# The modulation sums of a two-part transformer kernel given out anew over three stages, and the first two attention steps taken into the value stage

### What does this kernel compute?

```python
def first_block(x, c, ctx, c_ctx, w_ada, b_ada, ...):
    silu_c, silu_cc = jax.nn.silu(c), jax.nn.silu(c_ctx)
    for l in range(DEPTH):                                  # DEPTH = 2
        mod_x = (silu_c @ w_ada[l] + b_ada[l])[:, None, :]  # w_ada[l]: 1024 x 6144
        mod_c = (silu_cc @ w_ada[l] + b_ada[l])[None, None, :]
        ...                                                 # each split in six: shift, scale, gate, twice
        hx = modulate(rms_norm(x, g_norm1[l]), sh1_x, sc1_x)
        ...                                                 # q, k, v of 16 heads for x and ctx: h @ w_in[l]
        ...                                                 # three kinds of attention, softmax in each
        x = x + gt1_x * (jnp.concatenate([oa, ob, oc], axis=-1) @ w_out[l])
        hx2 = modulate(rms_norm(x, g_norm2[l]), sh2_x, sc2_x)
        x = x + gt2_x * conv_ffn(hx2, w_up[l], conv_w[l], conv_b[l], w_down[l])
        ...                                                 # layer 0: the same for ctx
    return x

def conv_ffn(h, w_up, conv_w, conv_b, w_down):
    ug = dwconv3(h @ w_up, conv_w, conv_b)
    u, g = jnp.split(ug, 2, axis=-1)
    return (jax.nn.silu(g) * u) @ w_down

def reference(...):
    x = first_block(...)
    return second_block(x, ...)                             # two more layers of another kind
```

### What does the change do?

It has two parts.

**Sums.** The 48 sums are given out anew: 3 in out0 (steps 2, 4 and 6), 28 in up0, 17 in down0. In up0 the first turn, which is written out, has one at each of its four steps; turns 1 to 8 have one at steps 1, 2 and 3; turns 9 and 10 have none, as before. A sum at an even step stands directly behind that step's eviction; at odd steps it stays behind the Silu. In down0 steps 0 to 4 have one, and then two steps of every three. `SUM_EARLY` becomes 31. POOL's instructions stay as they are but for the chunk at which the buffers change.

**Attention.** In layer 0 step 1's scores, maximum and exponentials move into the value stage as well: PE makes them in the middle of it, in banks 2 and 3, once the first three value tiles are evicted; ACT makes the exponentials behind the last eviction and ahead of the table load. In layer 1, where they were already there, ACT's exponentials of step 1 move from the middle of the value stage to behind its last eviction. The first scores behind the value stage wait for four tiles only, and the fifth is waited for by step 2 (layer 0) or 3 (layer 1). What work is done stays the same in both parts.

```diff
--- before.py
+++ after.py
@@ -48,8 +48,9 @@
 ADA_FIRST = 2 * KT
 EARLY = 3
 RAW_AT = 8
-SUM_OUT, SUM_UP = 7, 18
-SUM_EARLY = SUM_OUT + SUM_UP
+SUM_OUT, SUM_UP = 3, 18
+SUM_EARLY = SUM_OUT + 3 * SUM_UP // 2 + 1
+SUM_DOWN = [j for j in range(24) if j % 3 < 2 or j == 2]
 DOWN_PARTS = (8, 8, 6)
 TILES2 = ((0, 16), (16, 128), (144, 128))
 GLA_LEVELS = 7
@@ -526,8 +527,8 @@
                 p = PAIRS[idx]
                 self.p, self.idx, self.qt, self.diff, self.m = p, idx, qt, p >= 6, m
                 self.n, self.g, self.bank = n, PAIR_STEPS[0] * l + n, 6 + idx % 2
-                self.early = n <= l
-                self.scores = 4 + 2 * n if self.early else 2 * (n % 2)
+                self.early = n <= 1
+                self.scores = 4 if n == 0 else 6 if l and n == 1 else 2 * (n % 2)
                 self.nk, self.k0 = (T1, 0) if qt < 2 else (TC, TX)
                 self.opens, self.closes = m == 0, p < 6 or m == 1
                 self.first, self.last = qt == 0 and m == 0, ends
@@ -901,8 +902,10 @@
             def pair_attention(l):
                 def scores(st):
 
-                    if st.n >= 4 or st.n + l == 3:
+                    if st.n >= 4 - (l == 0):
                         pe.wait_ge(pair_exp, st.g - 1)
+                    if st.n == 2 + l:
+                        pe.wait_ge(*after_tile(S[f"v{l}"], 4))
                     b = st.scores
                     for qi, ki in ((0, 0), (0, 1), (1, 0)):
                         for c in range(2):
@@ -949,6 +952,8 @@
                         pe.wait_ge(qk_low, N_HEADT * l + 6)
                         pe.wait_ge(roped, N_ROPE * (l + 1))
                         pe.wait_ge(head_ln, N_HEADT * (l + 1))
+                    for t in range(3 * i * (1 - l)):
+                        pe.wait_ge(*after_tile(S[f"v{l}"], t))
                     scores(run[i])
 
                 yield early
@@ -1047,7 +1052,7 @@
                             rotated(N_HEADT - 1)
                     if i == 1 and t == 3:
                         early(0)
-                    if l == 1 and i == 2 and t == 0:
+                    if i == 2 and t == 1 - l:
                         early(1)
 
                 if l == 1:
@@ -1074,7 +1079,7 @@
                     pe.wait_ge(ada_row_ready, ADA_GROUPS)
                     turn_rows(7, ADA_GROUPS - 1, ada_rows)
 
-                for t in range(5):
+                for t in range(4):
                     pe.wait_ge(*after_tile(S[f"v{l}"], t))
                 pe.wait_ge(qk_low, N_HEADT * (l + 1))
                 pe.wait_ge(swap_ready, 64 * (l + 1))
@@ -1622,9 +1627,8 @@
                         head_root(N_HEADT - 1)
                     if i < 2:
                         head_high(N_HEADT - 2 + i)
-                    if i == 1:
-                        for st in pair_steps(l)[:l + 1]:
-                            exps(st)
+                    if i >= 1:
+                        exps(pair_steps(l)[i - 1])
 
                 act.preload_act_table_set("natural_log_exp_and_others")
                 for i in range(N_HEADT):
@@ -1670,8 +1674,8 @@
                         for v in range(2):
                             act.wait_ge(c_turned, v + 1)
                             act.activation(c_wide[:, v, :], ps[:, 4 + 2 * v, :], ACT.Copy).then_inc(c_wide_ready, 1)
-                    if l == 0 and s.j:
-                        sum_products(s.j - 1, products_a)
+                    if l == 0 and s.j in (2, 4, 6):
+                        sum_products(s.j // 2 - 1, products_a)
                 act.wait_ge(*after_tile(S[f"out{l}"], KT - 1))
                 square(n, KT - 1)
                 root(n)
@@ -1701,8 +1705,8 @@
                             round_act(s.k // 2 + 1, pair - 1)
                         act.wait_ge(conv_done, p0 + pair + 1)
                         act.activation(conv[:, r, 1, 0:tq], conv[:, r, 1, 0:tq], ACT.Silu).then_inc(silu_ready, 1)
-                        if l == 0 and not (isinstance(pair, int) and pair >= SUM_UP):
-                            sum_products(pair + SUM_OUT, products_a)
+                    if l == 0 and not (isinstance(s.j, int) and s.j >= 2 * SUM_UP) and (s.k or isinstance(s.i, int)):
+                        sum_products(s.i * 3 + (s.k + SUM_OUT), products_a)
                 round_act(FT - 1, FT - 1)
                 st = S[f"down{l}"]
                 act.preload_act_table_set("natural_log_exp_and_others")
@@ -1717,8 +1721,8 @@
                             gained(norms["pre_ffn1", 0], t)
                         else:
                             square(norms["n1", 1], t)
-                    if l == 0 and s.j < NADA - SUM_EARLY:
-                        sum_products(SUM_EARLY + s.j, products_b)
+                    if l == 0 and s.j in SUM_DOWN:
+                        sum_products(SUM_EARLY + SUM_DOWN.index(s.j), products_b)
 
 
             split(S["up1_0"], Step(0, 0, RING))
@@ -2336,7 +2340,7 @@
                 rest_rows(13)
                 split(st, Step(0, 2, RING))
                 head_low(N_HEADT - 1)
-                for first in pair_steps(l)[:l + 1]:
+                for first in pair_steps(l)[:2]:
                     largest(first)
                 split(st, Step(0, 3, RING))
                 rest_rows(15)
```

### What does the profiler show before the change?

One profiled execution on the slowest core, in us unless ns is written; L12 is line 12 of the kernel. 1 busy time (PEld: TensorE's weight loads), 2 busy tenths in 40 slices (PEclk: granted clock), 3 DMA queues, 4 the chain that ended last, 5 costly groups with the idle time before them and its releaser, 6 DMA issues.

```text
span 2472.5 us, 46933 instructions
## 1 busy us (share of the span) xinstructions
PE 2346.7 (95%) x17349; PEld 2129.3 (86%) x17349; DVE 1530.2 (62%) x2405; ACT 1316.3 (53%) x2439; POOL 408.2 (17%) x348
## 2 busy tenths in 40 slices
PE   7999989999887999999999999999999999998998
PEld 5786768888665878999999888999999998898998
DVE  5436586666555555885665774676556647666764
ACT  4536556665555464655444646454454445555553
POOL 1214465652882031000000000000000000000000
PEclk9999989999998999999999999999999998999999
DMA  7750133434443302556555432445545563344654
GB/s 298 225 171 10 35 127 133 145 139 121 143 152 116 95 26 81 176 173 183 168 173 170 146 107 99 154 162 178 174 134 188 168 183 107 103 156 143 194 178 130
DMA packets 101200, 356.43 MB, mean 144 GB/s; under 512 B 11344, under 2 KB 13040, under 8 KB 101072
## 3 DMA queue, kind: packets, MB, share of 16 engines
q1 hardware_dynamic: 86704, 304.45, 38.2%
q0 software_dynamic: 14368, 50.24, 6.2%
HBM read 352.55 MB, written 1.05 MB: 143 GB/s over the span
## 4 chain that ended last, share of the span: by engine, by line
PE 76%; DVE 9%; POOL 5%; issue 4%; ACT 4%; DMA 1%; DVEq 1%; ACTq 0%; SPq 0%; POOLq 0%
PE ps L783 19%; PE ps L785 19%; PE ps L784 19%; POOL products_b L744 4%; DVE wl L1796 3%; PE ps L800 2%; PE ps L801 2%; PE ps L804 2%; PE ps L923 2%; PE ps L938 2%; PE ps L909 2%; ACT wh L1321 1%; DMA ada_raw<-in_w_ada 1%; PE ps L845 1%; DVE conv L2387 1%
## 5 line engine op out<-in xcount | busy, mean ns | idle before, releaser
L1796 DVE TENSOR_TENSOR wl<-raw,wh 128x1024 fp32r<-128x1024 f32 x574 | 773.5, 1349 | 560.7 <-ACT wh L1321 559.6
L783 PE MATMUL ps<-hH,wh 128*128 128x272 f32 (+2 forms) x2864 | 886.3, 309 | 9.5 <-DVE silu L2435 3.1
L784 PE MATMUL ps<-hL,wh 128*128 128x272 f32 (+2 forms) x2864 | 872.1, 305 | 0.0
L785 PE MATMUL ps<-hH,wl 128*128 128x272 f32 (+2 forms) x2864 | 871.9, 304 | 0.0
L1321 ACT ACTIVATE wh<-raw 128x1024 fp32r<-128x1024 f32 x574 | 602.3, 1052 | 256.9 <-PE ps L785 231.8
L783 PEld LDWEIGHTS ps<-hH,wh 128*128 128x128 f32 x2864 | 543.2, 190 | 41.6 <-issue 8.3
L784 PEld LDWEIGHTS ps<-hL,wh 128*128 128x128 f32 x2864 | 543.3, 190 | 19.9 <-issue 0.5
L785 PEld LDWEIGHTS ps<-hH,wl 128*128 128x128 f32 x2864 | 543.4, 190 | 19.0
L783 PE MATMUL ps<-actH,wh 128*128 128x272 f32 (+2 forms) x1136 | 347.9, 306 | 20.0 <-DVE wl L1796 19.0
L785 PE MATMUL ps<-actH,wl 128*128 128x272 f32 (+2 forms) x1136 | 347.3, 306 | 0.0
L784 PE MATMUL ps<-actL,wh 128*128 128x272 f32 (+2 forms) x1136 | 346.2, 305 | 0.0
(11 more groups left out here) (308 smaller groups left out, 3224.0 us busy)
## 6 DMA issues: line engine op xcount, KB each, us to landing
raw<-in_w_ffn_gu SPq DMA_DIRECT2D x176, 512.0 KB, 3.5
raw<-in_w_mix SPq DMA_DIRECT2D x98, 512.0 KB, 3.5
raw<-in_w_up SPq DMA_DIRECT2D x88, 512.0 KB, 3.5
raw<-in_w_ffn_down SPq DMA_DIRECT2D x64, 512.0 KB, 3.5
ada_rest<-in_w_ada POOLq DMA_DIRECT2D x32, 512.0 KB, 4.6
raw<-in_w_out SPq DMA_DIRECT2D x32, 512.0 KB, 3.4
raw<-in_w_down SPq DMA_DIRECT2D x32, 512.0 KB, 3.5
raw<-in_w_qk SPq DMA_DIRECT2D x26, 512.0 KB, 4.3
```

The costliest lines, as they stand in the source:

```text
L783: pe.matmul(out, a_h, b_h, start=start, stop=False)
L784: pe.matmul(out, a_h, b_l, start=False, stop=False)
L785: return pe.matmul(out, a_l, b_h, start=False, stop=stop)
L1796: dve.tensor_tensor(wl[:, slot, :], raw[:, slot, :], wh[:, slot, :].bitcast(F32), ALU.subtract).then_inc(l_split, 1)
```

### How long did it take before?

| | us |
|---|---|
| median of 3 runs | 2470.73 |
| the runs | 2468.18, 2470.73, 2471.03 |
| the profiled execution | 2474.26 |
| its span, first to last instruction | 2472.5 |
| mean granted clock of TensorE | 0.975 |
| PE busy | 2346.7 (95%) |
| DVE, ACT, POOL busy | 1530.2, 1316.3, 408.2 |

### Faster or slower?

Change in run time: +0.36%.

The changed kernel takes 2479.29 us (median of 9 runs, 2473.94 to 2483.41), the kernel before 2470.93 (9 runs, 2468.18 to 2472.88): a ratio of 1.0036, 95% interval 1.0026 to 1.0046, so 6.4 to 11.4 us slower. The forecast was 2479 us, slower.

The account below looks back on a forecast made before the run. It took PE to bound up0 (10.88 us a pair, 0.39 free on the other engines) and the cycle of sums to bound down0. 43 - 24.5 - 7.1 - 3.2 = +8.2, taken as +8, gave 2479 us; range 2444 to 2490.

Parts of the forecast that it names:

- The rival in which ACT's idle 90 us take the sums: up0: additional sums vanish in ACT's idle time, up0 keeps its 232 us; 2429 us in all; chance 0.08.
- Forecast +43: up0: ten more sums lengthen the chain of ACT, DVE and POOL past PE's time, 43 us more.
- the 275 named as a sign: up0: the stage would be 275 us long in the changed trace, with PE's share there 0.85.
- The halves of a turn: up0: the half as now takes 10.49 us, the half with the additional sum 16.2; a turn 26.7 against PE's 21.76.
- The first turn and the relief at the end: up0: the written-out first turn costs 6.6 us; turns 9 and 10, without sums, give 3 back.
- one of about 5 us a turn: up0: PE waits for `wl`, one wait of about 5 us in each turn.
- Forecast -24.5: down0: six sums fewer, so PE ends 21 us earlier and the last sum comes 3.3 us sooner; rounded to 24.5.
- Forecast -7.1: End of out0: the norm's wait behind the last matmul falls from 8.7 to 1.6 us; range -5 to -8.
- Forecast -2.9 and -0.3: Attention: PE's turn starts 2.9 us earlier in layer 0; layer 1's scores gain 0.3 us; 3.2 in all.
- the splits at step 3: up0: each turn's `wl` asks 1.4 us into POOL's first product, loses and takes 4.4 us; this case's chance 0.60.
- the rival in which the waiting split always gets the boundary: up0 and down0: the waiting `wl` goes first at each product boundary; up0 costs 23 us, total 2447; chance 0.20.
- win, lose, win, lose: up0 and down0: contested `wl` requests win and lose against POOL's products alternately, as read from the profile rows.

Follow-up runs that it names:

- four_mid: Changed kernel with only 4 of the 10 additional sums in up0, 3 in out0 and down0's 23 of before: 2472.78 us.
- small products: Changed kernel with POOL multiplying 16 of 1024 columns and ACT's sums reading another tile, so most of layer 1's modulation is left out: 2420.02 us.
- attention alone: Kernel before with all parts of the diff that don't concern the sums: 2464.92 us, ratio 0.9979.
- the two parts alone: Kernel before with only the attention part, 2464.92 us, and kernel before with only the redistribution of the sums, 2480.31 us.
- where POOL waits: Changed kernel with one more wait: behind each mid-turn sum of up0 POOL starts its next products only after DVE's split: 2487.60 us.
- three edits here: Changed kernel with POOL waiting for the split, 2487.60 us; with the additional sum in two, 2463.28 us; with both sums in two, 2462.14 us.

### Why was the prediction right, point by point?

- **What bounds the kernel.** Right. up0 had 0.39 us a pair to spare and no more; even the first additional sums cost (four_mid's 257.6 us). The rival in which ACT's idle 90 us take the sums is excluded, but what it had in mind is shown: with small products they do take them.
- **up0.** Forecast +43, measured +43.2 (the stage takes 285.4 us and not the 275 named as a sign, since the 232 us they start from leave out its first 10; PE's share is 0.89, not 0.85). The halves of a turn were forecast at 16.2 and 10.49 us; Silu to Silu they take 16.1 (by difference, 26.58 less 10.47) and 10.47 (411.13 to 421.60). The first turn and the relief at the end were sized loosely: eight turns (seven of 26.58, the last, with the split of 3.34, of 25.64) give 37.7 over 21.76 each, where I had 39.4, and first turn and relief leave 5.5, where I had 6.6 less 3.
- **PE's waits there.** I had forecast one of about 5 us a turn. It is 2.9 to 3.3 us in seven turns of nine (31.9 in all), with a second of 1.1 to 1.3 in six; the rest is the clock, 0.96 in up0 after 0.99 before: PE's own work grew from 242.1 us to 253.6. I had charged nothing for it, and in the sum that holds, since the chain, not PE, sets the turn.
- **down0.** Forecast -24.5, measured -23.5: matmuls -20.2 (21 forecast), the last sum -3.3 (3.3 forecast).
- **out0.** Forecast -7.1 at its end, measured -7.1. Left out: the norm's own work is 1.8 us shorter too (5.37 us up to up0 instead of 7.16; with five sums in out0 6.78, so it goes with POOL's products).
- **Attention.** Forecast -2.9 and -0.3. The wait for the first exponentials is gone as forecast: from the value stage to the first product with the values it is 13.2 and 13.7 us in the two profiled kernels without this part and 8.7 to 10.3 in the twelve with it. Part of that is the clock, at which I had put nothing: 0.50 there before, 0.74 and 0.56 in the changed kernel, 1.00 with attention alone. The other differences of the table (+0.7 and -0.6 in layer 0, -1.4 in layer 1) are no evidence: the value stage takes 157.7 to 160.4 us and the attention steps 98.1 to 101.2 in kernels that are equal there (at 101.2 the granted clock is 0.97 to 0.98, at 98.1 it is 1.00), and in layer 1 attention alone shows 10.0 us behind the value stage, like the kernel before, and the changed kernel 8.5. In the medians the part alone gives 5.7 us, where I had 3.2. Layer 1's share is not settled.
- **The sum.** The terms I forecast come to +8.2, those measured to +43.2 - 23.5 - 7.1 - 1.8 - 3.4 - 1.4 = +6.0 (3.4 and 1.4 as the table has them for attention, good to a few us as just said), and the untouched rest is 1.8 shorter in that one execution. The medians differ by 8.4. The mechanism of each large term is what the runs show; that the total falls within 0.3 us of the forecast is luck, for I had given it 10 us either way, the measured terms add up to 2 us less, and the medians of the two parts alone to +3.9.
- **The contest.** That the splits at step 3 lose it was right, in eight turns of eight, and the rival in which the waiting split always gets the boundary was wrong. What it costs is shown where POOL waits: 3.05 us of that half turn. My reading of the rows as win, lose, win, lose was wrong as a rule. In down0 after, two wins follow each other:

```profile
669.19 2.05 DVE L1800 TENSOR_TENSOR wl<-raw,wh 128x1024 fp32r<-128x1024 f32 x1 [1.26 <-ACT wh L1326]
...
677.08 1.44 DVE L1800 TENSOR_TENSOR wl<-raw,wh 128x1024 fp32r<-128x1024 f32 x1 [2.17 <-ACT wh L1326]
683.14 4.43 DVE L1800 TENSOR_TENSOR wl<-raw,wh 128x1024 fp32r<-128x1024 f32 x1 [4.62 <-ACT wh L1326]
```

What the profiles do go by is how POOL came to its products. In the timelines of the nine kernels whose products are 128x1024 throughout: where POOL had been idle before the first product of a pair, the split that asked into it won, 190 times of 190, whether it asked 0.9 or 2.3 us into it. Where the pair began right behind a weight load with no idle time, the split asked 1.4 to 1.7 us into it and lost 112 times; the 32 that won (669.19 is one) all stood right behind a split that had itself waited and taken 3.4 us or more. Why, no run here settles, and since these loops repeat few phases, the counts are many copies of few cases.

### What carries over to other kernels?

A filler that fits an engine's idle time may still not fit the chain through that engine: read how long one pass of the loop takes on the non-bounding engines beside the bounding one (here 10.49 against 10.88 us), and lay the new instruction into that pass with all that it starts on other engines. When a wait for a shared resource is taken away at one place of a periodic loop, look for where in the period it comes back; three edits here moved it to another split, two of them for a gain of 12 to 16 us in up0 and one for a loss of 10, and it went only in kernels whose turns, read in their profiles, have no request in the losing stretch; nobody here knew beforehand which they would be. Compare such loops by their period, stage by stage, since some 11 us of scatter in the stages behind layer 1's out stage, which no kernel here touches (1491.3 to 1502.7 us), hide what the whole run can tell.

### What did the runs show of the hardware?

- A VectorE TENSOR_TENSOR on two SBUF inputs that loses against GpSimd products waits for every product that is ready, not for one instruction: 4.28 us with two products of 2.36, 4.53 with four of 1.24. The Trainium skill ("SBUF — State Buffer", section "Who interferes with whom") has the shared port held for a whole instruction, and issue order deciding. The first is too little by these rows. The second doesn't give them either: the splits of 4.28 us had asked 0.83 us before POOL's second product began, and the split of 6.25 us 0.44 us before the first (though within POOL's issue of a weight load).
- At a boundary between two products either side can go first: the split in all 190 cases in which POOL had been idle before the pair, POOL in 112 of 144 in which the pair stood right behind a weight load.
- A pair of products that lets a split in at its boundary takes 5.75 us instead of 4.72 to 4.74.
- Halving the products costs POOL some 0.25 us per pair of products (4.72 to 4.97 us for the same columns).
